# Three K tiles of a gate product multiplied inside the last attention head, in other PSUM banks

### What does this kernel compute?

```python
    proj = h @ p["w_in"]
    ...
    f_in, q_lat, ckv, krope, g_f, g_a = jnp.split(proj, cuts, axis=-1)
    ...
    a_out = fr @ p["w_four"]
    ...
    o = _attend(q_full, k_full, v).reshape(B, N, N_HEADS * V_DIM) @ p["w_attn_proj"]

    merged = jax.nn.sigmoid(g_f) * a_out + jax.nn.sigmoid(g_a) * o
    return merged @ p["w_out"], ckv_n, krope
```

### What does the change do?

For column tile m = 0 the two products change their PSUM pairs: the Fourier gate goes to pair 1 and the attention projection to pair 0; for all other m the pairs are as before. K tiles 0, 1 and 2 of the Fourier gate product of m = 0 are multiplied inside the last head: before its first scores, after its second scores and after the second values; `gate_f` of m = 0 takes the remaining five. The gate product of m = 1 waits until p2 of m = 0 has been made. The prompt output of the last head goes to bank 6 instead of bank 3.

```diff
--- before.py
+++ after.py
@@ -75,6 +75,7 @@
 
 
 MERGE_P, OUT_P = 10, 18
+EARLY_TILES = 3
 MIX_PAIRS = OUT_P + KT // 2
 MIX_CHUNKS = 2 * MIX_PAIRS
 CREDIT = 2
@@ -401,6 +402,12 @@
             return rstd if n % 2 else sq
 
         root_cols = nmx
+
+        def merge_pairs(m):
+            return (0, 1) if m else (1, 0)
+
+        def prompt_out(h):
+            return bank(1 if h + 1 < HEADS else 6, 0, P)
 
         def token_block(v, b):
             return v[:, b * P:(b + 1) * P]
@@ -1049,17 +1056,22 @@
                 for m in range(0, KT):
                     n0 = l * KT + m
 
+                    fourier_pair, attention_pair = merge_pairs(m)
+
                     def gate_f():
                         chunk(mixp + MERGE_P + m, 0)
                         pe.wait_ge(s_sgf, n0 + START)
-                        dense(pairb(0), 0, [(k, k) for k in range(KT)], h_hi, h_lo).then_inc(s_gf, 1)
+                        if m == 1:
+                            pe.wait_ge(s_p2, n0 + START)
+                        dense(pairb(fourier_pair), 0, [(k, k) for k in range(0 if m else EARLY_TILES, KT)], h_hi, h_lo,
+                              first=m > 0).then_inc(s_gf, 1)
 
                     def attn_out():
                         pe.wait_ge(s_p2, n0 + START)
                         pe.wait_ge(s_olo, (l + 1) * OT)
-                        dense(pair(1), 0, [(KT + k, k) for k in range(3)], ot_hi, ot_lo, last=False).then_inc(s_chunk, 1)
+                        dense(pair(attention_pair), 0, [(KT + k, k) for k in range(3)], ot_hi, ot_lo, last=False).then_inc(s_chunk, 1)
                         chunk(mixp + MERGE_P + m, 1)
-                        dense(pair(1), 1, [(KT, 3)], ot_hi, ot_lo, first=False).then_inc(s_op, 1)
+                        dense(pair(attention_pair), 1, [(KT, 3)], ot_hi, ot_lo, first=False).then_inc(s_op, 1)
 
                     def gate_a():
                         chunk(mixp + MERGE_P + m, 1)
@@ -1181,18 +1193,27 @@
                         if h == 0:
                             pe.wait_ge(s_frlo, (l + 1) * 5)
                     pe.wait_ge(s_exp, t0 + j + 1)
-                    out, v_in = (bank(7), ex[j % 2]) if j < 6 else (bank(1 if following else 3, 0, P), ex[j % 2][:, 0:P])
+                    out, v_in = (bank(7), ex[j % 2]) if j < 6 else (prompt_out(h), ex[j % 2][:, 0:P])
                     nc.tensor.matmul(out, vals[b][:, j, :], v_in, start=j in (0, 6), stop=j in (5, 6)).then_inc(s_pv, 1)
 
                 if following:
                     mixer_chunk_of(mixp, c1)
                     queries(hd + 1, c1 % 2, False)
                     queries(hd + 1, c1 % 2, True)
+                def early_gate(tiles):
+                    if not following:
+                        chunk(mixp + MERGE_P, 0)
+                        pe.wait_ge(s_sgf, l * KT + START)
+                        dense(pairb(merge_pairs(0)[0]), 0, [(k, k) for k in tiles], h_hi, h_lo, first=0 in tiles, last=False)
+
+                early_gate([0])
                 scores(0)
                 scores(1)
+                early_gate([1])
                 values(0)
                 scores(2)
                 values(1)
+                early_gate([2])
                 scores(3)
                 if following:
                     pe.wait_ge(s_rowc, hd + 1)
@@ -1673,7 +1694,7 @@
                 act.wait_ge(s_olo, hd // 2)
                 for dst, rows in ((o32, o_rows), (sums, s_rows)):
                     nc.scalar.activation(two(dst[o_rows]), bank(7)[rows].rearrange("p (a n) -> p a n", a=2), ACT.Copy)
-                    ins = nc.scalar.activation(pro(dst[o_rows]), bank(1 if (hd + 1) % HEADS else 3, 0, P)[rows], ACT.Copy)
+                    ins = nc.scalar.activation(pro(dst[o_rows]), prompt_out(hd % HEADS)[rows], ACT.Copy)
                 ins.then_inc(s_o32, 1)
 
             def o_hi(l, t):
@@ -2250,8 +2271,8 @@
                     n0 = l * KT + m
                     dve.wait_ge(s_gf, n0 + 1)
                     dve.wait_ge(s_mlo, n0 + START)
-                    nc.vector.tensor_copy(bias_a[:], shifts(0))
-                    tt(sgf, pair(0), rstd, ALU.mult).then_inc(s_gfsc, 1)
+                    nc.vector.tensor_copy(bias_a[:], shifts(merge_pairs(m)[0]))
+                    tt(sgf, pair(merge_pairs(m)[0]), rstd, ALU.mult).then_inc(s_gfsc, 1)
                     late_parts(l, m, 0)
                     weight_lo(2 * (mixp + MERGE_P + m) + 2)
                     late_parts(l, m, 1)
@@ -2263,7 +2284,7 @@
                     tt(sga, pair(2), rstd, ALU.mult).then_inc(s_gasc, 1)
                     dve.wait_ge(s_op, n0 + 1)
                     dve.wait_ge(s_sga, n0 + 1 + START)
-                    tt(p2, pair(1), sga, ALU.mult).then_inc(s_p2, 1)
+                    tt(p2, pair(merge_pairs(m)[1]), sga, ALU.mult).then_inc(s_p2, 1)
                     dve.wait_ge(s_chunk, used(mixp + MERGE_P + m, 1))
                     dve.wait_ge(s_sgf, n0 + 1 + START)
                     tt(p1, pair(3), sgf, ALU.mult).then_inc(s_p1, 1)
```

### What does the profiler show before the change?

How to read it: one execution, slowest core, us unless ns; L and a number is a source line. 1 busy time by engine, 2 the same in 40 slices (tenths; PEclk the granted TensorE clock), 3 DMA queues, 4 the chain that set the end, 5 groups by cost and what they waited for, 6 DMA issues and landing times. The chain is left out here.

```text
span 2740.7 us, 44474 instructions
## 1 busy us (share of the span) xinstructions
PE 2664.8 (97%) x17686; PEld 2522.9 (92%) x17686; DVE 2091.2 (76%) x2836; ACT 1212.5 (44%) x2002; POOL 623.1 (23%) x323
## 2 busy tenths in 40 slices
PE   6999999999999999999999999999999999999997
PEld 3999999977899999999989999999779999999997
DVE  6978879766567788887888879887665668786876
ACT  5533435556422543343564335255563235443433
POOL 1322412023000124232321413310230003242230
PEclk9999999999999999999999999999999999999999
DMA  6434232211243243433224242312113322222312
GB/s 234 159 119 134 83 123 76 67 44 31 74 128 103 100 165 112 131 102 110 92 100 154 92 140 97 110 62 70 30 37 108 128 83 82 93 76 72 108 47 77
DMA packets 87405, 270.90 MB, mean 99 GB/s; under 512 B 8672, under 2 KB 12000, under 8 KB 87072
## 3 DMA queue, kind: packets, MB, share of 16 engines
q1 hardware_dynamic: 85760, 263.51, 29.3%
q10 hardware_dynamic: 1440, 4.56, 0.5%
HBM read 265.12 MB, written 2.92 MB: 98 GB/s over the span
## 5 line engine op out<-in xcount | busy, mean ns | idle before, releaser
L677 POOL TENSOR_TENSOR sums_raw<-raw_pairs 128x1024 f32<-128x1024 f32 x88 | 238.4, 2709 | 1617.1 <-DVE weights_lo L1791 1033.2
L705 PE MATMUL ps<-h_hi,weights_hi 128*128 128x322 f32 (+1 forms) x1408 | 440.5, 313 | 8.2 <-DVE t_lo L1791 3.1
L709 PE MATMUL ps<-h_hi,weights_lo 128*128 128x322 f32 (+1 forms) x1408 | 437.5, 311 | 0.0
L707 PE MATMUL ps<-h_lo,weights_hi 128*128 128x322 f32 (+1 forms) x1408 | 437.0, 310 | 0.0
L1791 DVE TENSOR_TENSOR weights_lo<-sums_raw,weights_hi 128x1024 fp32r<-128x1024 f32 (+2 forms) x296 | 329.6, 1114 | 57.1 <-ACT weights_hi L1315 27.0
L705 PE MATMUL ps<-t_hi,weights_hi 128*128 128x322 f32 (+1 forms) x1056 | 330.4, 313 | 5.3 <-DVE h_lo L1791 5.3
L705 PE MATMUL ps<-a_hi,weights_hi 128*128 128x320 f32 x1408 | 325.1, 312 | 5.1 <-DVE tmp L1993 3.5
L709 PE MATMUL ps<-t_hi,weights_lo 128*128 128x322 f32 (+1 forms) x1056 | 327.4, 310 | 0.0
L707 PE MATMUL ps<-t_lo,weights_hi 128*128 128x322 f32 (+1 forms) x1056 | 326.3, 309 | 0.0
L707 PE MATMUL ps<-a_lo,weights_hi 128*128 128x320 f32 x1408 | 321.4, 309 | 0.0
L709 PE MATMUL ps<-a_hi,weights_lo 128*128 128x320 f32 x1408 | 321.4, 309 | 0.0
(11 more groups left out here) (288 smaller groups left out, 5704.9 us busy)
## 6 DMA issues: line engine op xcount, KB each, us to landing
raw_pairs<-in_w_up SPq DMA_DIRECT2D x87, 1024.0 KB, 5.0
wm<-in_w_mod SPq DMA_DIRECT2D x72, 512.0 KB, 3.9
raw<-in_w_merge SPq DMA_DIRECT2D x32, 704.0 KB, 4.2
sums_raw<-in_w_down SPq DMA_DIRECT2D x56, 384.0 KB, 3.2
sums_raw<-in_w_down SPq DMA_DIRECT2D x64, 320.0 KB, 3.0
wm<-in_w_mod SPq DMA_DIRECT2D x48, 256.0 KB, 2.9
raw<-in_w_in SPq DMA_DIRECT2D x16, 512.0 KB, 3.5
late_wm<-in_w_mod SPq DMA_DIRECT2D x16, 512.0 KB, 3.7
```

What stands on the lines that cost most here:

```text
L677: nc.gpsimd.tensor_tensor(sums_raw[:, UNIT:3 * UNIT].rearrange("p (s c) -> p s c", s=2), w.rearrange("p (s c) -> p s c", s=2)[:, :, 0:UNIT ...
L705: nc.tensor.matmul(out, whi, v, start=first, stop=False)
L707: nc.tensor.matmul(out, whi, v, start=False, stop=False)
L709: mm = nc.tensor.matmul(out, wlo, v, start=False, stop=last)
```

### How fast was the old version?

| what | value |
|---|---|
| median of 3 runs | 2743.41 us |
| the profiled execution, time | 2742.45 us |
| the profiled execution, span | 2740.7 us |
| granted TensorE clock, mean | 0.997 |
| TensorE busy | 2664.8 us, 97% |
| VectorE busy | 2091.2 us, 76% |
| ScalarE busy | 1212.5 us, 44% |
| GpSimd busy | 623.1 us, 23% |
| TensorE's waits from 2056 to 2095 us (layer 1) | 0.8 us for ot_hi (L1667), 0.6 us for tmp (L1676), 0.6 us for mix_w_lo (L1763) |
| TensorE's waits from 2088.9 to 2190 us | the same one for mix_w_lo, no other |

### Did it help?

New time over old: 1.0040, so close to no change.

The changed kernel takes 2756.46 us (median of 5 runs, 2752.50 to 2757.74) against 2743.41 us before: a ratio of 1.0040 with a 95% interval of 1.0029 to 1.0050. It is slower by 13 us, and the interval, taken on 2743.41 us, reaches from 8 to 14 us. The profiled execution is the fastest of the five: 2752.50 us, with a span 8.8 us longer than before.

A forecast was written before the change was run, and what follows sets the result against it. TensorE, busy 97% of the span, was taken as the limit. A loss of 3.3 us a layer, the 0.9 us gain counted in, made 6.6 us for two layers: 2743.4 + 6.6 = 2750.0 us, range 2747.2 to 2752.0.

The forecast's parts named there:

- the first early tile: Last head, before its first scores: one K tile falls into TensorE's idle time and costs nothing, gaining 0.9 us a layer.
- the second and third tile: Last head, between scores and values: no idle time stands there, so these tiles are only moved, with no gain.
- the 0.6 us behind them: Last head, after the first scores: TensorE idles 0.58 us for the copy of the previous head's output.
- the new wait: Merge, gate product of column tile 1: waits for p2, so TensorE starts at about 2091.9 instead of 2088.53, 3.4 us later.
- nothing gives it back in the merge: Merge, behind the gate product of column tile 1: TensorE shows no further wait, so 3.3 us a layer stay lost.
- Taking the delay up in the feed-forward stage: Other side: later feed-forward waits absorb p2's delay and early tiles fill hidden gaps; about 2740 us, no separate chance given.
- the sum: Whole kernel: 3.3 us a layer for two layers, 6.6 us added to 2743.4 us, giving 2750.0 us.

### Why was the prediction wrong?

**The main cause.** The change makes TensorE wait for a multiplication on VectorE (p2 of column tile 0) before it may write the gate product of column tile 1 into the same PSUM banks. That wait is 4.87 us a layer where 0.55 us stood before, and it also costs TensorE its clock: the granted clock fell to half during it, and the product behind it took 9.16 us instead of 7.24 us. With the two pairs kept in their swapped roles for all column tiles, so that this wait does not arise, and all three early tiles left in place, the kernel took 2743.23 us against 2743.98 us of the kernel before (ratio 0.9995, interval 0.9986 to 1.0004): the loss was gone.

**Right: the first early tile is a gain of one tile.** The forecast was 0.9 us a layer, since only the first of the three tiles falls into idle time. The trace has 0.88 us, and the second and third tile neither gain nor cost. The tile went into the 0.78 us of idle time before the first scores; the 0.6 us behind them, which the prediction also counted to its room, stayed. With no early tile at all the kernel stayed slow, 2757.28 us.

**Right: the new wait, and its size.** It was read from VectorE's order of work that p2 comes behind the weights' low part, three modulation parts, the gate's scaling and the sigmoid, and that TensorE would start 3.4 us later than before, the tile's gain counted in. Measured: 4.31 - 0.88 = 3.43 us. The sum then took 3.3 us, which makes 6.6 us of two layers instead of 6.9. From the weights to p2 VectorE took 5.03 us after and 5.04 us before.

**Right: nothing gives it back in the merge.** No later wait of the merge became shorter, and there was none to shorten: TensorE had shown no wait there from 2089 to 2190 us. Taking the delay up in the feed-forward stage, which would have given 2740 us, did not happen either: the changed kernel was 6.29 us behind after layer 0's gate product of m = 1 (753.53 against 747.24) and 6.40 us behind in the feed-forward stages that follow (1354.02 against 1347.62).

**Wrong: the sum left out what the wait does to the clock.** The prediction priced idle time at its own length, 3.3 us a layer and 6.6 us in all, which gave 2750.0 us. It had no term for the matmuls behind the wait. That term measured 1.92 us in layer 1 (9.16 us instead of 7.24) and 1.94 us in layer 0 (9.17 us instead of 7.23), 3.9 us in all. It is shown apart from the wait: with 32 matmuls issued into the same wait, the granted clock stayed at 1.00, the product behind it took 7.25 us, and the kernel took 2751.58 us, 7.6 us over before, where wait less tile give 6.9 us. The size rests on the traces: by the medians the filled kernel is only 1.4 us faster than the changed kernel timed beside it (2753.02 us), and the intervals overlap. The Trainium skill, page "TensorE: Matmul & The Clock Gate", section "What's actually happening", says the same in general: the clock has two levels, and idle TensorE falls to the lower one; this case's traces agree, 1.00 before the wait and 0.50 behind it.

**The sum as it should have been.** -0.88 + 4.31 + 1.92 = 5.35 us in layer 1 and 5.39 us in layer 0, so 2743.4 + 10.7 = 2754.1 us. The measured median is 2756.46 us, and a second timing of the same kernel gave 2753.02 us (ratio 1.0035, interval 1.0021 to 1.0049). The sum lies between the two and inside both intervals. The 2 us to the first median are not assigned to a row. Executions of this one kernel lie between 2752.3 and 2757.7 us, and traces show the clock at 0.83 or at 1.00 in the same unchanged stretch.

**The range was too narrow above.** 2752.0 us as the upper end left 2 us over the sum for all that a new idle gap might bring with it. That the gap would be almost 5 us long follows from the prediction's own numbers: 0.55 us of old wait, 0.9 us of earlier finish and a start 3.4 us later make 4.85 us, and 4.87 us were measured.

### What carries over to other kernels?

Swapping buffers to start one piece of work early moves a dependency to the point where they are swapped back: look there for who reads the buffer last and what stands ahead of that reader in its engine's queue. Keeping the swapped roles to the end removed the wait at no cost here. When a change puts TensorE to idle for several microseconds, price the idle time and also the matmuls behind it at the lower clock, here 1.9 us behind a wait of 4.9 us. And of work moved "into" a busy stage count only the part that fills idle time seen in the trace: here one tile of three.

### What did the runs show of the hardware?

- One wait of 4.87 us in a stretch that is otherwise fully busy brought the granted clock to half, during the wait or right behind it, in all six instances seen in three traces (the changed kernel twice, and the one without early tiles, two layers each). How much of the following product ran slowly varied: in layer 1, 1.92 us were lost in both traces of the changed kernel and 1.53 us without early tiles; in layer 0, 1.94, 1.90 and 1.41 us.
- Matmuls whose results nobody reads hold the clock just as well: 32 of them, 4.85 us, kept it at 1.00.
- Waits of about 2 us are in between. Behind the same wait near 1350 us, 2.1 to 2.2 us long in all six traces, the granted clock over 8 us was 0.79 in two of them (the kernel before, and the one with the filled wait) and 1.00 in the other four. Where it fell, it cost 1.5 us (5.13 against 3.60 us for the same four K tiles).
